# RWKV chunk inversion: T^T formed by a TensorE transpose and a ScalarE copy instead of by a second product and a second subtraction

### Which function is being tuned?

```python
def step(S, xs):
    r_t, w_t, kk_t, a_t, v_t, k_t = xs
    sk = jnp.einsum('bhvk,bhk->bhv', S, kk_t)
    S = S * w_t[:, :, None, :] - sk[..., None] * (a_t * kk_t)[:, :, None, :] + v_t[..., :, None] * k_t[..., None, :]
    return S, jnp.einsum('bhvk,bhk->bhv', S, r_t)
```

### What was edited?

Each level updates only T by a product; in the last level only T^T is updated, as before. From the second level on, TensorE transposes T (four transposes per direction, into bank 4 or 7, right after M T), and ScalarE copies the result into `TmT`, which the correction product waits for. ScalarE's evacuations of the `early_pair` rows are spread between the levels.

```diff
@@ TensorE, rwkv_stream
                         last.then_inc(sem(f"inv_MT{d}"), 1)
+                        if j > 1:
+                            for h in range(4):
+                                last = nc.tensor.transpose(bk(4 + 3 * d, 4, P)[:, h, :], Tm[d][:, h, :], ident)
+                            last.then_inc(sem("inv_turned"), 1)
                     if l == 0:
                         early_pair()
                     for d in range(2):
                         pe.wait_ge(sem(f"inv_P{d}"), n)
-                        for h in range(4 if j < LEVELS else 0):
-                            mm(bk(3 + 3 * d, 4, P)[:, h, :], TmT[d][:, h, :], P1[d][:, h, :], start=True, stop=True)
+                        if j > 1:
+                            pe.wait_ge(sem("inv_TT"), 2 * (LEVELS - 1) * (k - 1) + 2 * (j - 2) + d + 1)
                         for h in range(4):
-                            last = mm(bk(4 + 3 * d, 4, P)[:, h, :], P1[d][:, h, :],
-                                      TmT[d][:, h, :], start=True, stop=True)
+                            a, b = (TmT[d], P1[d]) if j < LEVELS else (P1[d], TmT[d])
+                            last = mm(bk(3 + 3 * d, 4, P)[:, h, :], a[:, h, :], b[:, h, :], start=True, stop=True)
                         last.then_inc(sem(f"inv_TP{d}"), 1)
@@ ScalarE, rwkv
                     if l == 0:
-                        early_rows(9 if st == 0 else 8)
+                        early_rows(3 if st == 0 else 2)
                     else:
                         project(l, GATES[3 * st:3 + 2 * st])
+                    for j in range(1, LEVELS + 1):
+                        for d in range(2 if j > 1 else 0):
+                            act.wait_ge(sem("inv_turned"), 2 * (LEVELS - 1) * (k - 1) + 2 * (j - 2) + d + 1)
+                            af(TmT[d], bk(4 + 3 * d, 4, P), ACT.Copy).then_inc(sem("inv_TT"), 1)
+                        if l == 0:
+                            early_rows(1)
@@ VectorE, rwkv_stream
                         dve.wait_ge(sem(f"inv_TP{d}"), n)
-                        if j < LEVELS:
-                            sub(Tm[d], Tm[d], bk(3 + 3 * d, 4, P))
-                        sub(TmT[d], TmT[d], bk(4 + 3 * d, 4, P)).then_inc(sem(f"inv_T{d}"), 1)
+                        T = Tm[d] if j < LEVELS else TmT[d]
+                        sub(T, T, bk(3 + 3 * d, 4, P)).then_inc(sem(f"inv_T{d}"), 1)
```

### Where does the old version spend its time?

One profiled execution on the slowest core, in us unless ns is written; L12 is line 12 of the kernel. 1 busy time (PEld: TensorE's weight loads), 2 busy tenths in 40 slices (PEclk: granted clock), 3 DMA queues, 4 the chain that ended last, 5 costly groups with the idle time before them and its releaser, 6 DMA issues.

```text
span 2095.6 us, 25603 instructions
## 1 busy us (share of the span) xinstructions
PE 1984.0 (95%) x11064; PEld 1477.4 (71%) x11064; DVE 486.6 (23%) x1024; ACT 229.4 (11%) x485; POOL 11.6 (1%) x24
## 2 busy tenths in 40 slices
PE   6999899998999989999998899999999999999996
PEld 3776668886888877787887766666666666577653
DVE  1244344313000033455423310000111000200103
ACT  0120002101000022200310200000000000000001
POOL 0000000000000000000000000000000000000000
PEclk8999999999999999999999899999999999999999
DMA  9436453332243343201130599999999999988794
GB/s 390 177 102 241 163 204 142 127 132 121 102 180 125 155 161 123 101 21 43 54 129 1 239 420 421 421 421 421 421 421 421 421 420 421 421 327 297 265 413 169
DMA packets 73567, 510.97 MB, mean 244 GB/s; under 512 B 9202, under 2 KB 10674, under 8 KB 11892
## 3 DMA queue, kind: packets, MB, share of 16 engines
q1 hardware_dynamic: 72820, 508.76, 61.4%
q0 software_dynamic: 640, 0.66, 0.1%
HBM read 507.68 MB, written 1.70 MB: 243 GB/s over the span
## 4 chain that ended last, share of the span: by engine, by line
PE 54%; DMA 5%; DVE 2%; ACT 0%; SPq 0%; issue 0%; ACTq 0%; DVEq 0%
PE bank L583 22%; PE bank L1033 10%; PE bank L1047 7%; DMA area<-in_moe 5%; PE bank L1057 5%; PE bank L900 3%; PE bank L783 1%; PE bank L1068 1%; PE bank L781 1%; PE bank L923 1%; PE bank L1040 1%; PE bank L773 1%; DVE area L1455 1%; SPq L499 0%; PE bank L752 0%; PE bank L753 0%
## 5 line engine op out<-in xcount | busy, mean ns | idle before, releaser
L583 PE MATMUL bank<-hT,area 128*128 128x256 f32 (+1 forms) x2080 | 461.4, 382 | 8.8 <-DVE hT L1458 8.8
L583 PEld LDWEIGHTS bank<-hT,area 128*128 128x128 f32 (+1 forms) x2080 | 392.9, 190 | 72.6 <-issue 11.5
L583 PE MATMUL bank<-area,mixer 128*128 128x256 f32 (+1 forms) x1408 | 309.5, 375 | 1.0 <-ACT mixer L1407 1.0
L583 PEld LDWEIGHTS bank<-area,mixer 128*128 128x128 f32 (+1 forms) x1408 | 256.6, 188 | 51.1 <-issue 20.6
L1033 PE MATMUL bank<-area,mixer 128*64 128x256 f32 x2240 | 255.2, 381 | 5.8 <-DMA area<-in_moe 5.8
L1453 DVE TENSOR_TENSOR hT<-hT,bank 128x256 f32<-128x256 f32 x154 | 64.8, 421 | 720.5 <-ACT hT L1384 581.0
L1033 PEld LDWEIGHTS bank<-area,mixer 128*64 128x64 f32 x2240 | 161.5, 137 | 98.5 <-issue 31.3
L1047 PE MATMUL bank<-area,hT 128*128 128x512 f32 x336 | 154.1, 601 | 0.5 <-ACT hT L1414 0.5
L1057 PE MATMUL bank<-area,hT 128*64 128x512 f32 x560 | 127.7, 598 | 2.8 <-DMA area<-in_moe 2.3
L1047 PEld LDWEIGHTS bank<-area,hT 128*128 128x128 f32 x336 | 61.4, 190 | 72.4 <-issue 71.0
L596 PE MATMUL bank<-area,cS 128*32 128x256 f32 x768 | 93.3, 402 | 18.6 <-DMA area<-in_ada 18.5
(11 more groups left out here) (287 smaller groups left out, 1446.5 us busy)
## 6 DMA issues: line engine op xcount, KB each, us to landing
area<-in_moe SPq DMA_DIRECT2D x336, 1024.0 KB, 24.9
area<-in_mix SPq DMA_DIRECT2D x62, 1024.0 KB, 4.9
area<-in_ada SPq DMA_DIRECT2D x48, 1024.0 KB, 6.9
area<-in_dense SPq DMA_DIRECT2D x33, 1024.0 KB, 6.8
cst<-in_cst SPq DMA_DIRECT2D x1, 2125.5 KB, 11.6
xT<-in_xT SPq DMA_DIRECT2D x1, 1024.0 KB, 21.1
out_yT<-xT SPq DMA_DIRECT2D x4, 256.0 KB, 2.5
mixer<-in_wbB SPq DMA_DIRECT2D x2, 256.0 KB
```

Of the source, the lines that this page charges most:

```text
L583: last = mm(out, a, b, start=(n == 0), stop=(n == len(pairs) - 1), **kw)
```

### What were the times without the change?

| what | value |
|---|---|
| measured, three runs | 2096.61 us median (2094.55 to 2096.95) |
| profiled execution | 2097.36 us, span 2095.6 us |
| TensorE busy | 1984.0 us (95%) |
| VectorE busy | 486.6 us (23%) |
| ScalarE busy | 229.4 us (11%) |
| L773, L781, L783 on TensorE | 52.3, 43.4 and 50.6 us busy |
| L1455 on VectorE (subtractions, one 128 x 512 from PSUM) | x106, 684 ns each, 68.2 us |
| granted TensorE clock, mean | 0.985 |

### What was predicted before the run?

TensorE bounds the inversion, with small gaps from VectorE. Four middle levels save 6.3 us, the first 1.8, the last loses 0.2: 7.8 us a pass, 31 us for four, giving 2066 us, between 2056 and 2077 us.

### Did it help?

The kernel now needs 1.4% less time.

The changed kernel took 2067.23 us (median of four runs, 2065.61 to 2068.68) against 2096.2 us for the kernel before it (median of four, 2094.55 to 2096.95). The ratio is 0.9862, with a 95% interval of 0.9850 to 0.9873: 29.0 us less, and by the interval between 26.6 and 31.4 us. The profiled execution took 2065.61 us, with a span of 2063.8 us.

A forecast was written before the change was run, and what follows sets the result against it.

The forecast's parts named there:

- The rival by which VectorE's relief is all of it: Inversion, T turned by an ordinary product: TensorE would have the room, so no change, 2067 us; no chance given.
- the one by which TensorE's work is all of it: Inversion, one more VectorE subtraction in five levels: VectorE has slack, so no change, 2067 us; no chance given.
- Two groups of products out, two groups of transposes in: Each middle inversion level: TensorE loses two of six product groups (1.79 us) and gains two transpose groups (0.94 us).
- VectorE's gap closes: Middle inversion level: one subtraction fewer per direction, so the 0.74 us wait, mostly before the second M T, goes.
- The first level: First level of each inversion: it has no transposes and saves some 1.8 us.
- the last one: Last inversion level: already had one correction, pays 0.94 us for transposes, gets the gap back, loses about 0.2 us.
- the 7.8 us that it wrote: One inversion pass: predicted saving over four middle levels (6.3 us), the first and the last; four passes save 31 us.
- The prediction's strongest way to a slower kernel: Inversion levels: transpose group costs 0.89 us, copy wait about 0.8 us in both directions; about 2113 us; slower: chance 0.03.
- the copy be done just as its product is due: Inversion: ScalarE's 598 ns copy runs beside the other direction's M T and transposes, or the early pair, ready in time.
- The saving reaches the end: Stages behind the inversions: all 31 us lies on the path; expert weights stream after layer 1's mixer and move forward.
- the 14 us expected: Inversion with one more VectorE subtraction: the 20 levels having it together cost about 14 us, time about 2081 us.

### Why was the prediction right?

The prediction was 2066 us, between 2056 and 2077 us, and the kernel took 2067.23 us against 2096.2 us before. A level of the inversion forms the product M T for each of two directions in turn, and from it a correction that VectorE subtracts from T; the next M T needs the new T. Before the change a second product formed the correction of T^T as well, and VectorE subtracted that too. The main cause: in this stage TensorE sets the pace, and each level lost two pieces of TensorE's timeline: T^T comes from a transpose (0.43 us for four heads) and no longer from a second product (0.89 us), and the wait of TensorE for VectorE's second subtraction is nearly closed. Together that made each of the four inversions 7.55 to 7.59 us shorter, 30.3 us of TensorE's timeline; the measured difference is 29.0 us (26.6 to 31.4 us). The third part of the change, ScalarE's work on other rows spread between the levels, exists in layer 0 only; layer 1 gained as much without it (7.58 against 7.55 us), so none of the saving is seen to come from it.

**The split of the saving.** With T turned by an ordinary product instead of a transpose, and all else as in the change, the kernel took 2087.97 us and the four inversions were 18.3 us longer than after the change: this is what the cheaper turn gives. What is left of the 30.3 us, 12.0 us, is the gap that VectorE's second subtraction had kept open. Giving VectorE that subtraction back, with TensorE's work untouched, cost 11.9 us (2079.08 us). There the wait came back in front of the other direction's M T, but of the same kind: two subtractions in a row behind a correction, covered by one group of four products. The two parts come from separate runs and add up: 18.3 + 11.9 = 30.2 us. The rival by which VectorE's relief is all of it would have left the first of these runs at 2067 us, and the one by which TensorE's work is all of it would have left the second there.

**Two groups of products out, two groups of transposes in.** The prediction took 0.89 us for four float32 products and 0.47 us for four transposes, from the busy time of the 48 transposes in the attention. The four took 0.43 us between starts (960.49 to 960.92 us), slightly less. Each transpose record lasts 273 ns by itself, but the next starts before it ends; to cost the group by that duration would have given 1.09 us and the wrong sign for this term. The Trainium skill, page "TensorE: Matmul & The Clock Gate", Part 4: PE-mode transpose, gives about 275 ns for a 128 x 128 bf16 transpose in one kernel; the trace agrees, here for float32, with 273 ns for one, and shows that in a row of four one costs 0.11 us. The same page of the Trainium skill also says that the full clock does not engage for transposes; here the granted clock stood at 1.00, the upper of its two levels (2.4 GHz), through the inversions with transposes as in those without, with products on either side of each group, so nothing was paid for that.

**VectorE's gap closes, but for 0.17 us.** The prediction had 0.74 us of a middle level's 6.11 us outside TensorE's six groups, and let all of it close. The level after the change takes 4.60 us, of which four groups of products (3.57 us) and two of transposes (0.86 us) are 4.43 us; 0.17 us stayed. So a middle level saved 1.51 us, in both layers, and not 1.59 us, which is what the prediction's terms add up to: the gap gave 0.17 us less and the transposes 0.08 us more. The first level saved 1.74 us in layer 1 (5.51 us to 3.78 us, predicted 1.8) and the last one lost 0.12 us there (4.48 us to 4.60 us) and 0.23 us in layer 0 (predicted 0.2). The prediction's own terms make 7.9 us a pass, not the 7.8 us that it wrote; against the 7.6 us measured, the four middle levels are most of the difference.

**A better order of signals would not have been enough.** In the kernel before, with T signalled before the subtraction of T^T, the time was 2089.12 us, 7.4 us less: the second M T no longer waits, but in layer 1 the multiplication by which VectorE masks M T does, behind the second subtraction. In layer 0, where other products of TensorE (3.65 us) lie between M T and the corrections, this order alone gave all of VectorE's part (2.99 us of an inversion, as much as with T turned by a product); in layer 1 it gave 1.57 of 3.02 us. The rest needed the subtraction to be taken away from VectorE.

**ScalarE's copy has nothing to spare in layer 1.** The prediction's strongest way to a slower kernel had a group of transposes cost a full 0.89 us and the corrections wait about 0.8 us for the copy in both directions. Neither came. But the prediction let the copy be done just as its product is due, and in layer 1 it is a little late: the second direction's correction loses 0.12 us behind it (its first product starts at 963.19 us, 0.14 us after the copy's end at 963.05 us). This adds nothing to the level, because the first direction's next M T has to wait for VectorE's subtraction anyway: in layer 0, where the copy is ready about 4 us ahead, that M T loses about 0.15 us behind the subtraction; in layer 1, where the copy has already cost 0.12 us, it loses 0.03 us; and a middle level saved 1.51 us in both. With every T copied twice, so that T^T came 0.50 us later, the kernel took 2070.95 us, each level of layer 1 became 0.46 us longer and those of layer 0 not at all. So 0.04 us was left: that the copy stayed free in layer 1 was partly luck.

**The saving reaches the end.** The stages behind moved forward as a whole: the router's products start 29.5 us earlier, and the first expert weights are fetched 28.8 us earlier. What is missing of the 30.3 us was lost between the two inversions of layer 1, which took 42.60 us before and 43.53 us after. There, behind a pause of 3.57 us, pairs of TensorE's products start up to 1.84 us apart in both kernels before they come 0.86 us apart again, and in the profiled execution of the changed kernel that lasted a pair longer: the mean granted clock of the stretch was 0.92 against 0.96, and the same products kept TensorE busy for 37.3 us against 36.4 us. With the changed kernel and an extra subtraction, a turn by a product or a second copy the stretch took 42.4 to 42.7 us, and with the kernel before and the other order of signals 43.9 us, so this loss does not come from the change.

### What carries over to other kernels?

Where an engine in order alternates between two chains, a second result that only the next-but-one step needs should not be computed on the engine that the next step waits for: T^T, made from T by a transpose and copied by an engine with time to spare (ScalarE, 11% busy), took 30 us off TensorE's timeline. Cost short operations by the distance between their starts in a row, not by the duration of one, and check separately what the busy engine saves and what its waits give back; here the two were 18 and 12 us. Before moving a copy to another engine, look how long the products between its source and its use last, and count the handoffs: a copy of 0.6 us behind 0.9 us of other work had only 0.04 us left, and behind 3.65 us more it did not matter.

### What did the runs show of the hardware that was not expected?

A 128 x 512 float32 subtraction from PSUM on VectorE lasts 686 to 690 ns behind a pause, but four in a row took 2.48 us: each starts 0.60 us after the one before it. The Trainium skill, page "VectorE: DVE Perf Modes", section "The TRN2 errata — SBUF-src ops pay a fixed extra latency per instruction", gives a formula for a float32 tensor_tensor add that makes 691 ns at 512 elements; the trace agrees for one and shows less for each further one in a row. For this reason giving VectorE one more subtraction in 20 levels cost 11.9 us and not the 14 us expected from 0.70 us each. ScalarE is alike: two copies of 128 x 512 that last 0.60 and 0.59 us started 0.50 us apart.
